# Two-block transformer step on one core: order of small loads, bias write, and VectorE/ScalarE work in the attention and mLSTM projections

### What is the reference?

```python
# first block, with w_ada giving nine shift/scale/gate vectors from c
h = h + 0.5 * g1 * swiglu(modulate(rmsnorm(h, norm_ffn1), sh1, sc1), w_ffn1_up, w_ffn1_down)
h = h + g2 * hybrid_mixer(modulate(rmsnorm(h, norm_mix), sh2, sc2), ...)   # w_in, delta rule, convolutions
h = h + 0.5 * g3 * swiglu(modulate(rmsnorm(h, norm_ffn2), sh3, sc3), w_ffn2_up, w_ffn2_down)
h = rmsnorm(h, norm_final)
# second block, layer 0: differential attention, then a squared-relu mlp
qkv = rmsnorm(h, attn_norm) @ attn_w_in                       # 1024 -> 3072
bias = rel_table[t5_causal_bucket(max(dist, 0))]              # 8 heads
logits = q @ k * scale + bias, masked where dist < 0
attn = softmax(logits[0]) - lam * softmax(logits[1])
# second block, layer 1: mLSTM, then a squared-relu mlp
qk = silu(causal_depthwise_conv(proj[:, :1024], conv_w, conv_b))   # 4 taps
v, o_pre = proj[:, 1024:2048], proj[:, 2048:3072]
i_pre, log_f = gates[:, :4] + b_i, log_sigmoid(gates[:, 4:] + b_f) # cumulative sums and maxima of these
out = (sigmoid(o_pre) * rmsnorm(mlstm_chunkwise(q, k, v, i_pre, log_f))) @ w_out
```

### What was edited?

Five orders change. (1) The small loads on SyncE's queue come four weight loads earlier. (2) In the down projections TensorE does the `ada` and `mod` sums ahead of the sums of squares. (3) The write of the bias rows to DRAM is issued by ScalarE in the start-up instead of in the mixer. (4) In the attention projection VectorE does the lambda operations, the mask addition on `tz` and the copy behind it in one stretch after the fifth bank, ahead of the next weight split. (5) In the mLSTM the fourth convolution goes ahead of the gate rows, and on ScalarE the split of the third `mvo` slab goes behind the SiLU, the exponential and the logarithm; the bank of the second `mvo` slab is emptied behind the scans. One small product (`gain_at("attn")`) also moves, from the set-up to just before the first feed-forward.

```diff
--- before.py
+++ after.py
@@ -569,21 +569,21 @@
                 load(i)
                 if i == 0:
                     sp.dma_start(cst[:, 0:512], A["consts"][:, 0:512]).then_inc(s("consts_in"), 16)
-                if i == 14:
+                if i == 10:
                     sp.dma_start(cst[:, 512:], A["consts"][:, 512:]).then_inc(s("consts_rest"), 16)
-                if i == 16:
+                if i == 12:
                     wba_in = A["w_in"][0].rearrange("(k p) n -> p k n", p=P)[:, :, 5632:5664]
                     sp.dma_start(wba, wba_in).then_inc(s("wba_in"), 16)
+                if 13 <= i < 17:
+                    j, n = i - 13, ("a_log_fwd", "a_log_bwd", "dt_bias_fwd", "dt_bias_bwd")[i - 13]
+                    sp.dma_start(abc[:, j, :], A[n].broadcast_to([P, HD])).then_inc(s("abc_in"), 16)
                 if 17 <= i < 21:
-                    j, n = i - 17, ("a_log_fwd", "a_log_bwd", "dt_bias_fwd", "dt_bias_bwd")[i - 17]
-                    sp.dma_start(abc[:, j, :], A[n].broadcast_to([P, HD])).then_inc(s("abc_in"), 16)
-                if 21 <= i < 25:
-                    j, n = i - 21, ("q1", "q2", "k1", "k2")[i - 21]
+                    j, n = i - 17, ("q1", "q2", "k1", "k2")[i - 17]
                     sp.dma_start(lamv[:, j, :], A[f"attn_lambda_{n}_2"].broadcast_to([P, 64])).then_inc(s("small_in"), 16)
-                if 25 <= i < 27:
-                    sp.dma_start(bif[:, i - 25:i - 24], A[("mlstm_b_i_2", "mlstm_b_f_2")[i - 25]].rearrange("a h -> h a"))\
+                if 21 <= i < 23:
+                    sp.dma_start(bif[:, i - 21:i - 20], A[("mlstm_b_i_2", "mlstm_b_f_2")[i - 21]].rearrange("a h -> h a"))\
                         .then_inc(s("small_in"), 16)
-                if i == 27:
+                if i == 23:
                     sp.dma_start(wg2, A["mlstm_w_in_2"][0].rearrange("(k p) n -> p k n", p=P)[:, :, 3072:3080])\
                         .then_inc(s("small_in"), 16)
                 if i == cst2_after:
@@ -706,12 +706,12 @@
                 for g in range(4):
                     for q in range(3):
                         slab((name + "d", g, q), (name + "d", g), MIDS, q, 3, (s("mid_ready"), MID[name], 2))
+                    if g in downs:
+                        ada_sums(downs[g])
+                    if g in mods:
+                        mod_sums(mods[g])
                     if g:
                         squares(then, g - 1)
-                    if g in mods:
-                        mod_sums(mods[g])
-                    if g in downs:
-                        ada_sums(downs[g])
                 if then not in LATE:
                     squares(then, 3)
                 if 4 in mods:
@@ -1257,6 +1257,7 @@
             act.activation(rms, bank(2)[:, 0:S], ACT.Sqrt, scale=1.0 / D, bias=cc[:, 0:1]).then_inc(s("rms_ready"), 1)
             act.wait_ge(s("brow_ps"), 1)
             link(act.copy(brow, bank(6)[0:8, 0:384]))
+            act.dma_start(bias_dram, brow[:, None, :].broadcast_to([8, P, 384])).then_inc(s("brow_out"), 16)
             row_out(0)
             row_out(1)
             ahead(-1)
@@ -1303,8 +1304,6 @@
             def take_ya(j, h):
                 b, _ = plan.bank("ya", j, h)
                 act.wait_ge(halves_done, 2 * plan.slab[("ya", j)] + h + 1)
-                if (j, h) == (1, 0):
-                    act.wait_ge(s("brow_out"), 16)
                 act.copy(yao[j][:, 2 * h:2 * h + 2, :], two(b)).then_inc(bank_free[b], 1)
 
             def fill_pieces(items):
@@ -1335,6 +1334,7 @@
 
             def mixer():
                 norm("mix")
+                act.wait_ge(s("brow_out"), 16)
                 act.wait_ge(s("pads_zero"), 1)
                 act.wait_ge(s("abc_in"), 64)
                 pieces = fill_pieces(FIRST + FILL)
@@ -1345,8 +1345,6 @@
                         for k in range(KD):
                             op = act.activation(uf[:, k, :], uf[:, k, :], ACT.Identity, bias=mod_at(3)[:, k:k + 1])
                         op.then_inc(s("uf_full"), 1)
-                    if i == 1:
-                        act.dma_start(bias_dram, brow[:, None, :].broadcast_to([8, P, 384])).then_inc(s("brow_out"), 16)
                     if i == 3:
                         act.wait_ge(s("ba_ps"), 1)
                         act.activation(tk(TB).rearrange("p (a b) -> p a b", a=2),
@@ -1525,15 +1523,14 @@
                         silu2(j - 2)
                 silu2(2)
                 ahead(plan.slab[("mvo", 0)])
-                ahead(plan.slab[("mvo", 1)])
+                silu2(3)
                 act.wait_ge(s("m_x"), 1)
                 link(act.activation(rows2[:, 2, :], rows2[:, 2, :], ACT.Exp, scale=-1.0))
                 act.activation(rows2[:, 2, :], rows2[:, 2, :], ACT.Ln, bias=cc[0:4, 2:3]).then_inc(s("m_ln"), 1)
-                silu2(3)
-                ahead(plan.slab[("mvo", 2)])
+                ahead(plan.slab[("mvo", 1)])
                 act.wait_ge(s("m_m"), 1)
                 act.activation(rows2[:, 7, :], rows2[:, 7, :], ACT.Exp, scale=-1.0).then_inc(s("m_rows"), 1)
-                for j in range(3, 8):
+                for j in range(2, 8):
                     ahead(plan.slab[("mvo", j)])
                 act.wait_ge(s("m_acol"), 1)
                 act.copy(acol, bank(2)[:, 0:8].rearrange("p (t h) -> p t h", t=2)).then_inc(s("m_acol_in"), 1)
@@ -1744,7 +1741,6 @@
             dve.tensor_copy(prm[:, 0:ROWS1], bank(7)[:, 0:ROWS1])
             dve.tensor_copy(prm[:, P:P + ROWS2], bank(7)[:, P:P + ROWS2])
             link(dve.tensor_copy(prm[:, 2 * P:2 * P + ROWS3], bank(7)[:, 2 * P:2 * P + ROWS3]))
-            dve.tensor_tensor(gain_at("attn"), prm[:, NRM["final"]:NRM["final"] + KD], prm[:, NRM["attn"]:NRM["attn"] + KD], mul)
             mod_out(2)
             mod_out(3)
             g = gains("ffn1")
@@ -2141,30 +2137,26 @@
                                                       rstd, mul, mul)
                     link(op)
                 take(0)
-                for j in range(1, 12):
+                for j in range(1, 5):
                     if j > 1:
                         ahead(plan.slab[("aqkv", j)])
-                    if j < 5:
-                        take(j)
-                        first_norm(j - 1)
-                        continue
-                    if j == 5:
-                        dve.wait_ge(s("a_elam"), 1)
-                        link(dve.tensor_tensor(lam[:, 4:5], lam[:, 3:4], lam[:, 2:3], sub))
-                        link(dve.tensor_scalar(lam[:, 4:5], lam[:, 4:5], -LAMBDA_INIT, None, add))
-                        link(dve.tensor_scalar(lam[:, 6:7], prm[:, SUBLN:SUBLN + 1], 1.0 - LAMBDA_INIT, None, mul))
-                    if j == 6:
-                        dve.wait_ge(s("tz_in"), 16)
-                        dve.wait_ge(s("consts2_in"), 16)
-                        link(dve.tensor_tensor(tz[:, :, 0:S], tz[:, :, 0:S],
-                                               cs2("causal")[:, None, :].broadcast_to([P, 8, S]), add))
-                    if j == 7:
-                        dve.tensor_copy(tz[:, :, S:S + P], tz[:, :, P:S])
+                    take(j)
+                    first_norm(j - 1)
+                dve.wait_ge(s("a_elam"), 1)
+                link(dve.tensor_tensor(lam[:, 4:5], lam[:, 3:4], lam[:, 2:3], sub))
+                link(dve.tensor_scalar(lam[:, 4:5], lam[:, 4:5], -LAMBDA_INIT, None, add))
+                link(dve.tensor_scalar(lam[:, 6:7], prm[:, SUBLN:SUBLN + 1], 1.0 - LAMBDA_INIT, None, mul))
+                dve.wait_ge(s("tz_in"), 16)
+                dve.wait_ge(s("consts2_in"), 16)
+                link(dve.tensor_tensor(tz[:, :, 0:S], tz[:, :, 0:S], cs2("causal")[:, None, :].broadcast_to([P, 8, S]), add))
+                link(dve.tensor_copy(tz[:, :, S:S + P], tz[:, :, P:S]))
+                for j in range(5, 12):
+                    ahead(plan.slab[("aqkv", j)])
+                    take(j)
                     if j == 8:
                         g = prm[:, NRM["mlstm"]:NRM["mlstm"] + KD]
                         dve.tensor_tensor(wg2g, wg2, g[:, :, None].broadcast_to([P, KD, 2 * ML_H]), mul)\
                             .then_inc(s("wg_ready"), 1)
-                    take(j)
 
                 def scores(h):
                     dve.wait_ge(s("a_sc"), h + 1)
@@ -2223,8 +2215,9 @@
 
                 IG, X, T, LF, AR, CM, NCM, EM, ONE = range(9)
                 row = lambda k: rows2[0:4, k, :]
-                def conv2(n):
+                for n in range(4):
                     b, before = plan.bank("mqk", n)
+                    evict(("mqk", n), pad2[n % 2][:, :, 3:3 + S], rstd)
                     dve.wait_ge(bank_free[b], before + 1)
                     if n >= 2:
                         dve.wait_ge(s("m_qk"), n - 1)
@@ -2237,13 +2230,7 @@
                         if t < 3:
                             link(op)
                     op.then_inc(s("m_conv"), 1)
-
-                def gather(j):
```

(17 more changed lines are left out.)

### What does the profiler show before the change?

The page is one execution under the profiler, slowest core; times in us unless marked ns, Lnnn a source line. Parts: engine busy times, 40 slices in busy tenths (PEclk is TensorE's granted clock), DMA queues, the critical chain, the costliest instruction groups (busy, mean ns, idle before and its releaser), DMA issues.

```text
span 1572.9 us, 27891 instructions
## 1 busy us (share of the span) xinstructions
PE 1458.2 (93%) x12009; PEld 1300.3 (83%) x12009; DVE 985.9 (63%) x1295; ACT 710.1 (45%) x1089; POOL 537.1 (34%) x209
## 2 busy tenths in 40 slices
PE   6999999889889999899999998599999998899998
PEld 3888787868778888878888897498899996888998
DVE  4565545868965347566665585679945664789642
ACT  3545534533344234445555534545544454455432
POOL 0444432212112112334544342045453341345542
PEclk9999999989998899999999998799999998899999
DMA  9877676614133442457555543056555551255651
GB/s 354 269 236 251 237 269 191 150 53 135 55 108 135 142 138 99 136 188 239 188 181 192 197 163 111 1 161 188 187 188 185 164 160 55 87 163 189 201 167 51
DMA packets 236489, 258.16 MB, mean 164 GB/s; under 512 B 8457, under 2 KB 215759, under 8 KB 236367
## 3 DMA queue, kind: packets, MB, share of 16 engines
q1 hardware_dynamic: 232320, 252.35, 48.2%
q10 hardware_dynamic: 4047, 4.04, 1.4%
HBM read 253.75 MB, written 2.62 MB: 163 GB/s over the span
## 4 chain that ended last, share of the span: by engine, by line
PE 77%; DVE 15%; ACT 4%; issue 2%; DMA 1%; POOL 0%; DVEq 0%; SPq 0%; ACTq 0%
PE ps L658 31%; PE ps L652 23%; PE ps L654 11%; PE ps L625 2%; DVE w_lo L1600 2%; DVE sil L1800 2%; DVE mt L1800 2%; PE ps L910 2%; PE ps L688 1%; ACT w_hi L1117 1%; DVE cac L2236 1%; PE ps L884 1%; DMA raw<-in_w_ada 1%; PE ps L873 1%; PE ps L966 1%
## 5 line engine op out<-in xcount | busy, mean ns | idle before, releaser
L607 POOL TENSOR_TENSOR w_lo<-raw,w_hi 128x1024 fp32r<-128x1024 f32 (+1 forms) x204 | 536.6, 2632 | 1018.2 <-ACT w_hi L1117 1018.2
L1117 ACT CAST w_hi<-raw 128x1024 fp32r<-128x1024 f32 (+1 forms) x408 | 413.7, 1044 | 248.2 <-PE ps L658 181.4
L652 PE MATMUL ps<-u_hl,w_hi 128*128 128x512 f32 x1216 | 430.2, 399 | 4.3 <-DVE w_lo L1600 1.4
L658 PE MATMUL ps<-u_hl,w_hi 128*128 128x256 f32 x1856 | 361.4, 296 | 23.0 <-DVE w_lo L1600 4.5
L1600 DVE TENSOR_TENSOR w_lo<-raw,w_hi 128x1024 fp32r<-128x1024 f32 x204 | 291.4, 1431 | 122.4 <-ACT w_hi L1117 121.1
L654 PE MATMUL ps<-u_hl,w_lo 128*128 128x256 f32 x1216 | 340.1, 280 | 0.0
L658 PEld LDWEIGHTS ps<-u_hl,w_hi 128*128 128x128 f32 x1856 | 304.5, 202 | 34.2 <-issue 11.6
L652 PEld LDWEIGHTS ps<-u_hl,w_hi 128*128 128x128 f32 x1216 | 228.3, 188 | 68.0 <-issue 11.8
L658 PE MATMUL ps<-u_hl,w_lo 128*128 128x256 f32 x928 | 270.7, 292 | 0.0
L654 PEld LDWEIGHTS ps<-u_hl,w_lo 128*128 128x128 f32 x1216 | 229.3, 189 | 0.1
L658 PEld LDWEIGHTS ps<-u_hl,w_lo 128*128 128x128 f32 x928 | 186.6, 201 | 0.0
(11 more groups left out here) (366 smaller groups left out, 1678.1 us busy)
## 6 DMA issues: line engine op xcount, KB each, us to landing
raw<-in_mlp_w SPq DMA_DIRECT2D x64, 1024.0 KB, 5.2
raw<-in_w_ffn_up SPq DMA_DIRECT2D x44, 1024.0 KB, 5.1
raw<-in_w_ada SPq DMA_DIRECT2D x36, 1024.0 KB, 7.4
raw<-in_w_in SPq DMA_DIRECT2D x30, 1024.0 KB, 5.1
raw<-in_w_ffn_down SPq DMA_DIRECT2D x16, 1024.0 KB, 5.2
raw<-in_attn_w_in SPq DMA_DIRECT2D x12, 1024.0 KB, 4.9
raw<-in_mlstm_w_in SPq DMA_DIRECT2D x12, 1024.0 KB, 5.1
raw<-in_w_ffn_down SPq DMA_DIRECT2D x8, 768.0 KB, 4.2
```

Of the source, the lines that this page charges most:

```text
L607: pool.tensor_tensor(w_lo[half][:, 0:k, :], src, w_hi[half][:, 0:k, :].bitcast(F32), ALU.subtract).then_inc(low_ready(n, h)[0], 1)
L652: pe.matmul(two(b - 10 + m), x, z, start=(first and kt == ks.start), stop=False, skip_group_check=True)
L658: mm = pe.matmul(bank(b)[:, m * S:(m + 1) * S], a, z[c] if type(z) is tuple else z[:, c, :], start=(first and m == 0 and kt == ks.start an ...
L1117: act.copy(w_hi[t % HALVES][:, 0:k, :], src).then_inc(hi_ready, 1)
```

### What were the times without the change?

| | before |
|---|---|
| runs, us | 1574.73, 1568.10, 1570.22 |
| median, us | 1570.22 |
| the profiled execution's own time, us | 1574.73 |
| its span, us | 1572.9 |
| granted TensorE clock, mean | 0.959 |
| TensorE matmuls busy | 1458.2 us (93%) |
| VectorE busy | 985.9 us (63%) |
| ScalarE busy | 710.1 us (45%) |
| GpSimd busy | 537.1 us (34%) |
| chain of waits, by engine | PE 77%, DVE 15%, ACT 4%, issue 2%, DMA 1% |

### Faster or slower?

Change in run time: +1.7%.

| | before | after |
|---|---|---|
| median, us | 1570.23 | 1600.33 |
| lowest to highest, us | 1568.10 to 1574.73 | 1595.35 to 1600.72 |
| span of the profiled execution, us | 1572.9 | 1597.7 |
| TensorE matmuls busy, us | 1458.2 | 1461.1 |
| granted TensorE clock, mean | 0.959 | 0.954 |

The medians, of four executions each, differ by 30.1 us. Thirteen executions of the changed kernel are on record, 1593.31 to 1601.13 us, and their mean is 27.1 us above that of before. The ratio is 1.0172, 95% interval 1.0149 to 1.0194: slower by 27 us, 23 to 30. The forecast was 1579.7 us, 1573.5 to 1585.

A forecast was written before the change was run, and what follows sets the result against it. TensorE was taken to bound almost all of the time; start-up +3.3, attention +2.8 and mLSTM +3.8 us sum to +9.9, taken as +9.5, giving 1579.7 us, range 1573.5 to 1585.

The forecast's parts named there:

- The start-up was forecast at 3.3 us: Start-up: the bias-row write shares the DMA engines with the first weight slab, some 3 us later; moved product about 0.3; +3.3 us.
- the right meeting: Start-up: the bias-row write, 1.57 MB, runs beside the first weight slab of 1.05 MB, which lands some 3 us later.
- The attention was forecast at 2.8 us: Attention projection: lambda, mask addition and copy go first, so the next weight split ends at 932.2 or later; +2.8 us.
- The mask addition, counted at 4.50 us: Attention projection: the mask addition on VectorE, now ahead of the next weight split, takes 4.50 us.
- the inserted work: Attention projection, ahead of the weight split: lambda operations about 0.5 us, mask addition 4.50, copy about 0.7.
- The mLSTM was forecast at 3.8 us: mLSTM: the convolution ahead of the gate rows delays the third slab's cast and split, and the next slab's cast waits; +3.8 us.
- The first, for the third slab of `mvo`: mLSTM: TensorE, which resumed at 1270.23 us before, resumes near 1272 after the third slab's later cast and split.
- The second, for the fourth slab: mLSTM: the next slab's cast waits for the scans and the exponential, another 2 us.
- What was counted as zero: Reordered sums and earlier small loads: they have slack and count zero.
- The moved product, which the forecast put at 0.3 us: Start-up: the small product moved to just before the first feed-forward adds about 0.3 us.

### Why the forecast had the direction right and the size wrong

The kernel became 27 to 30 us slower (median 1570.23 to 1600.33), and the main cause is the write of the bias rows to DRAM in the start-up: with that write alone moved, the kernel before took 1587.88 us against 1567.58, and with that write alone put back, the changed kernel took 1580.72 against 1600.33. It accounts for about 20 us: the weight splits of the first feed-forward start 20.0 us later in the changed kernel's trace, and the medians differ by 20.3 (interval 15 to 26) and 19.6; the last two were not timed together, and by their ratios to the kernel before it is 14. The changed orders in the attention and in the mLSTM make up the rest.

**The start-up was forecast at 3.3 us and cost 20.0.** This is the step that failed. The forecast saw the right meeting, the write beside the first weight slab, but it let the two share the DMA engines by bytes. The packets say otherwise. From 34 to 50 us of the changed kernel (queue 10 is the write, queue 1 the weights):

```profile
q10 hardware_dynamic: 512, 0.79, 42.0%
q1 hardware_dynamic: 1009, 1.02, 18.8%
```

The columns are packets, MB and the share of 16 engines. 42.0% of 16 engines for 16 us over 512 packets is 0.21 us for a packet of 1.5 KB; the weights' 18.8% over 1009 packets is 0.048 us for one of 1 KB. So the write's 1024 packets took some 215 us of engine time, with 42% of the engines, 6.7 of 16, busy on average: that makes 32 us, and in the trace they run from 28.0 to 60.0 us. The weights' packets went one for one with the write's. From 37 to 45 us:

```profile
q10 hardware_dynamic: 262, 0.40, 41.9%
q1 hardware_dynamic: 261, 0.27, 9.4%
```

Through most of that stretch all the transfers together moved 70 to 93 GB/s, where the first feed-forward of the kernel before takes 248 to 259 (from 40 to 160 us). The slab, which landed 5.69 us after its issue in the kernel before, took 23.95. That makes the first weight split 17.5 us late. Behind it come 2.5 us from the clock: TensorE had stood for 16.7 us, and in the first 6 us of the feed-forward the granted clock was 0.59, where it was 1.00 before.

On the write's use of the engines, the Trainium skill, DMA: Bandwidth & Descriptors, section "Why a DMA increments its semaphore by 16 and not by 1", states that a transfer runs on the largest number of engines up to 16 that divides the slowest dimensions of both its sides; the write's is 8 on both. The trace agrees: never more than 8 of the write's packets ran at once. The Trainium skill, same page, section "Queues, rings and completion order", states that each engine goes round the queues that it has work for, packet by packet. The 262 and 261 packets agree; no run here varied the packets or the number of engines.

**The forecast could have been made from the trace of before.** There the write ran in the mixer, and the DMA rows show it. From 262 to 283 us of the kernel before:

```profile
DMA  0001444444444444447999995477999994444444
GB/s 0 0 0 20 50 56 47 53 53 47 56 47 53 47 50 53 53 60 131 196 243 242 242 213 76 50 94 140 224 238 237 249 202 50 50 50 50 53 50 53
...
q10 hardware_dynamic: 630, 0.97, 40.7%
```

By itself it moves 50 GB/s on four tenths of the engines. Weight slabs beside it took 20.8 us to land there too (the median of four from 258 to 300 us), but TensorE hardly waited for them: its longest wait for a split there, 3.1 us, is as long in the changed kernel, without the write. The mixer needs little: from 286 to 336 us of the changed kernel, without the write, all transfers came to 124 GB/s. Moving the write away gave back only about 1 us.

**That only the first slab matters was also wrong.** That was the first explanation after the result. With the write issued behind the first slab's splits the kernel took 1597.27 us against 1567.58, and 16.6 us more than with the write put back in the mixer: the first split was 1.9 us late, and those from the seventh on 16.0 to 16.6. The later loads are held up as well: in the changed kernel SyncE took 14.07 us to issue the third slab's load and 12.62 for the load of constants behind it, where these took 0.37 and 0.50 in the kernel before.

**The attention was forecast at 2.8 us and cost 7.5.** The mask addition, counted at 4.50 us, took 2.29, but the 128x1 lambda operation ahead of it took 2.26 instead of 0.15, until GpSimd's operation of 940.18 to 942.81 us was over: the disturbance went to another operation and did not vanish. The two errors cancel, by luck: the inserted work took 5.7 us, as counted. The forecast then took the weight split behind it as undisturbed (1.2 us), and here it failed: the split took 3.24, beside GpSimd's next one. The Trainium skill, SBUF — State Buffer, section "Who interferes with whom", states that a VectorE instruction with two inputs from SBUF contends with a GpSimd one that reads SBUF, over a port pair that is an exclusive lock; these rows agree. This makes TensorE wait 4.9 us. The other 2.6 were in no term of the forecast: after the wait the granted clock is 0.50. With only this order changed the kernel was 3.3 to 9.4 us slower, and with the wait filled by useless products the clock stayed at 1.00; they ran longer than the wait, so no time was gained.

**The mLSTM was forecast at 3.8 us and cost 2.4.** The forecast had two waits of TensorE. The first, for the third slab of `mvo`, grew as forecast in kind, from 2.0 to 3.5 us. The second, for the fourth slab, did not appear: the third slab ran at a granted clock of 0.52 for some 5.5 us and took 8.3 us instead of 7.5, and in that time the fourth slab's split was ready. With only this order changed the kernel was 3.0 to 8.6 us slower by the timed runs, 2.6 by its trace.

**What was counted as zero was zero.** With everything but the write left as changed, the weight splits through the first feed-forward started 0.8 us earlier to 0.1 us later than before, so the reordered sums, the earlier small loads and the moved product have no price there. The moved product, which the forecast put at 0.3 us, only took the place of the first normalization step beside GpSimd.

### What carries over to other kernels?

Price a transfer by its packets and by how many engines carry it, read from a stretch where it runs alone: bytes over the full rate gave 3 us here, and the cost was 20. Then place it where the weights' demand is low: beside a stretch that needs 250 GB/s it cost 17 to 20 us at both places that were tried, in the mixer about 1. A wait of TensorE has a second price, the lower clock behind it: here 2.6 us on top of 4.9.

### What did the runs show of the hardware?

- A write of 1.5 MB from 8 partitions moved about 50 GB/s alone, at 0.21 us for a packet of 1.5 KB, against 0.048 us for a weight packet of 1 KB. Whether the 0.21 us comes from the source in few partitions or from the destination was not tried.
- Beside it the weights' packets went one for one with the write's, 261 to 262 in 8 us.
- While it ran, SyncE's queue was held as well: one load of 4 KB took 10.15 us to issue.
- A 128x1 operation of VectorE took 2.26 us beside a GpSimd operation, and 0.15 without it.
- After 4.9 us without work TensorE ran at a granted clock of 0.50 (1.2 GHz) for 4.4 us; with 20 products of constants in the gap it was 1.00.
